# Memory value pages on the scalar engine's queue, next-tile scores at the end of the iteration, memory row turns at later items

## The diff under test

Value page loads move from SyncE's program to ScalarE's, except the first four; the ScalarE program issues four of them per iteration, behind the exponentials and two key-page copies. The scores of tile j+1 are computed at the end of iteration j and no longer at the start of iteration j+1; in odd iterations the fourth key page is turned ahead of them. ScalarE takes its exponentials ahead of its first two key-page copies, and copies the sample scores out behind the exponentials of the next iteration. The turn of the second memory row tile moves from item 15 to item 17 of its group, with its high and low halves at 18 and 19 (16 and 17 before); the high and low halves of the first tile move one item earlier.

```diff
+        def memory_value_page(e, n):
+            if n >= 4:
+                e.wait_ge(sem("mvs_lo"), upto("mvs_lo", n - 3))
+            e.dma_start(mvpage[:, n % 4, :, :],
+                        io["cache_mem_v"][0, n % DEC_B, :, n // DEC_B, :].rearrange("(c p) d -> p c d", p=P)
+                        ).then_inc(sem(f"mvb_ld{n % 4}"), 16)
...
# SyncE
             for n in range(4):
-                memory_value_page(n)
+                memory_value_page(e, n)
...
             for n in range(DEC_B, MH * DEC_B):
                 memory_key_page(n)
-                memory_value_page(n - 4)
 
             e.wait_ge(sem("ms_qk"), MH)
             C.load(e, 0)
-            for n in range(MH * DEC_B - 4, MH * DEC_B):
-                memory_value_page(n)
             C.load(e, 1)
...
# TensorE, items
                 if L == NI1 + 11:
                     NM.pe_turn(e, 0, lambda j: memx[:, j, :])
-                if L == NI1 + 15:
+                if L == NI1 + 17:
                     e.wait_ge(sem("nm_lo"), upto("nm_lo", 1))
                     NM.pe_turn(e, 1, lambda j: memx[:, j, :])
...
# TensorE, memory loop
             for j in range(NB + 2):
                 keys = DEC_B + 4 * j
-                if 1 <= j < NB:
-                    memory_scores(j)
                 if j < NB - 2:
                     turn_memory_keys(keys)
                     turn_memory_keys(keys + 1)
...
                 if j >= 2:
                     memory_values(j - 2, 1)
-                if j < NB - 2:
+                if j % 2 == 1 and j < NB - 2:
+                    turn_memory_keys(keys + 3)
+                if j + 1 < NB:
+                    memory_scores(j + 1)
+                if j % 2 == 0 and j < NB - 2:
                     turn_memory_keys(keys + 3)
                 if j % 2 == 0 and j < NB:
                     sample_memory_turn(j // 2)
...
# ScalarE, items
-                if L in (NI1 + 12, NI1 + 16):
-                    NM.act_hi(e, int(L == NI1 + 16))
+                if L in (NI1 + 11, NI1 + 18):
+                    NM.act_hi(e, int(L == NI1 + 18))
...
# ScalarE, memory loop
-                if j < NB - 2:
-                    memory_keys(keys)
-                    memory_keys(keys + 1)
                 if j < NB:
                     e.wait_ge(sem("ma_nm"), upto("ma_nm", j + 1))
...
                     x.then_inc(sem("ma_exp"), 1)
+                if 2 <= j < NB and j % 2 == 0:
+                    sample_scores_out(hh)
+                if j < NB - 2:
+                    memory_keys(keys)
+                    memory_keys(keys + 1)
+                if j < NB - 1:
+                    for n in range(4 * j + 4, 4 * j + 8):
+                        memory_value_page(e, n)
...
-                if j % 2 == 1 and j < NB - 2:
-                    sample_scores_out(hh + 1)
...
# VectorE, items
-                if L in (NI1 + 13, NI1 + 17):
-                    NM.dve_lo(e, int(L == NI1 + 17))
+                if L in (NI1 + 12, NI1 + 19):
+                    NM.dve_lo(e, int(L == NI1 + 19))
```

More of the change, by code:

```diff
@@ L820, in memory_key_page @@
                             ).then_inc(sem(f"mkb_ld{n % MKR}"), 16)
[L822 to L827, removed]
             for n in range(DEC_B):
```

## What the kernel has to compute

```python
def memory_kv(mem, g_src, w_kv, k_g):
    b, m, _ = mem.shape
    mk, mv = jnp.split(rms_norm(mem, g_src) @ w_kv, 2, axis=-1)
    mk = rms_norm(mk.reshape(b, m, MEM_HEADS, MEM_HEAD_DIM), k_g)
    return mk, mv.reshape(b, m, MEM_HEADS, MEM_HEAD_DIM)

def memory_sublayer(h, mk, mv, g, w_q, q_g, w_o):
    b, t, _ = h.shape
    q = rms_norm((rms_norm(h, g) @ w_q).reshape(b, t, MEM_HEADS, MEM_HEAD_DIM), q_g)
    logits = jnp.einsum('bthd,bmhd->bhtm', q, mk, preferred_element_type=jnp.float32) * MEM_SCALE
    p = jax.nn.softmax(logits, axis=-1).astype(mv.dtype)
    o = jnp.einsum('bhtm,bmhd->bthd', p, mv).reshape(b, t, MEM_HEADS * MEM_HEAD_DIM)
    return h + (o @ w_o).astype(h.dtype)
```

## The kernel as it stood

| | |
|---|---|
| median of 3 runs | 1904.49 us (1899.93 to 1910.47) |
| profiled execution, its own time | 1900.16 us |
| span of the profiled execution | 1898.4 us |
| mean granted TensorE clock | 0.955 |
| TensorE matmul busy | 1741.5 us (92%) |
| VectorE busy | 1115.7 us (59%) |
| ScalarE busy | 812.9 us (43%) |
| GpSimd busy | 732.3 us (39%) |
| chain that ended last | PE 70%, DVE 13%, ACT 6%, issue 4%, POOL 2%, DMA 2%, SPq 2% |
| key and value pages | 64 DMAs of 256 KB; 4.7 and 4.8 us from issue to landing |

### Profiler output for the unedited kernel

The page is one execution under the profiler, slowest core; times in us unless marked ns, Lnnn a source line. Parts: engine busy times, 40 slices in busy tenths (PEclk is TensorE's granted clock), DMA queues, the critical chain, the costliest instruction groups (busy, mean ns, idle before and its releaser), DMA issues.

```text
span 1898.4 us, 33808 instructions
## 1 busy us (share of the span) xinstructions
PE 1741.5 (92%) x13803; PEld 1189.1 (63%) x13803; DVE 1115.7 (59%) x1901; ACT 812.9 (43%) x1475; POOL 732.3 (39%) x705
## 2 busy tenths in 40 slices
PE   6889999998677889999977899899999999999998
PEld 3443345444344555444557644688888888898998
DVE  4845556688597875356645417788887878400000
ACT  5444468745633774342245505544444444210100
POOL 3131145798451110310022415666666666502200
PEclk9989999999897999999968999899999999999999
DMA  7030112111434110301054311221212113221201
GB/s 223 5 97 27 47 42 66 67 54 42 166 112 148 51 46 1 109 1 34 12 172 129 113 28 76 58 68 46 67 46 63 50 47 104 91 95 36 98 33 30
DMA packets 136548, 132.75 MB, mean 70 GB/s; under 512 B 15358, under 2 KB 109630, under 8 KB 136356
## 3 DMA queue, kind: packets, MB, share of 16 engines
q1 hardware_dynamic: 131466, 126.13, 21.1%
q10 hardware_dynamic: 4928, 4.46, 0.7%
HBM read 114.58 MB, written 15.98 MB: 69 GB/s over the span
## 4 chain that ended last, share of the span: by engine, by line
PE 70%; DVE 13%; ACT 6%; issue 4%; POOL 2%; DMA 2%; SPq 2%; ACTq 0%; DVEq 0%; POOLq 0%
PE PS L1521 22%; PE PS L937 5%; PE PS L938 5%; PE PS L939 5%; PE PS L1578 4%; PE PS L1579 4%; PE PS L1580 4%; ACT arena L1594 2%; ACT arena L1651 2%; PE PS L1076 2%; PE PS L1077 2%; PE PS L1078 2%; PE PS L1225 2%; PE PS L1237 1%; PE PS L1035 1%
## 5 line engine op out<-in xcount | busy, mean ns | idle before, releaser
L1521 PE MATMUL PS<-arena 128*128 128x272 f16 (+1 forms) x3696 | 430.6, 280 | 5.3 <-issue 5.3
L1521 PEld LDWEIGHTS PS<-arena 128*128 128x128 f16 (+1 forms) x3696 | 362.5, 98 | 73.4 <-issue 5.6
L1594 ACT ACTIVATE arena<-PS 128x512 f16<-128x512 f32 (+13 forms) x380 | 190.6, 529 | 259.1 <-PE PS L939 93.8
L368 POOL TENSOR_TENSOR arena<-arena 128x512 bf16<-128x512 f32 (+2 forms) x152 | 166.3, 1130 | 248.8 <-ACT arena L359 248.5
L1594 ACT ACTIVATE arena<-arena 128x512 f16<-128x512 f32 (+5 forms) x214 | 135.7, 657 | 233.8 <-PE PS L1521 117.4
L937 PE MATMUL PS<-arena 128*128 128x512 f16 (+3 forms) x656 | 233.4, 365 | 2.5 <-DVE arena L2538 1.4
L938 PE MATMUL PS<-arena 128*128 128x512 f16 (+3 forms) x656 | 232.8, 364 | 0.0
L939 PE MATMUL PS<-arena 128*128 128x512 bf16 (+3 forms) x656 | 232.5, 364 | 0.0
L1578 PE MATMUL PS<-arena 128*128 128x256 f16 (+1 forms) x792 | 216.0, 273 | 1.4 <-POOL arena L915 1.0
L1580 PE MATMUL PS<-arena 128*128 128x256 bf16 (+1 forms) x792 | 215.9, 273 | 0.0
L1579 PE MATMUL PS<-arena 128*128 128x256 f16 (+1 forms) x792 | 215.9, 273 | 0.0
(11 more groups left out here) (343 smaller groups left out, 3708.5 us busy)
## 6 DMA issues: line engine op xcount, KB each, us to landing
arena<-w_gu SPq DMA_DIRECT2D x44, 512.0 KB, 4.8
arena<-w_down SPq DMA_DIRECT2D x8, 1408.0 KB, 8.3
arena<-w_in SPq DMA_DIRECT2D x8, 1024.0 KB, 5.0
arena<-w_kv_mem SPq DMA_DIRECT2D x8, 1024.0 KB, 5.2
arena<-cache_mem_k SPq DMA_DIRECT2D x32, 256.0 KB, 4.7
arena<-cache_mem_v SPq DMA_DIRECT2D x32, 256.0 KB, 4.8
arena<-w_in SPq DMA_DIRECT2D x24, 256.0 KB, 3.8
arena<-x_prompt SPq DMA_DIRECT2D x9, 512.0 KB, 6.6
```

Of the source, the lines that this page charges most:

```text
L368: x = e.tensor_tensor(w_lo[self.slot(n)][:, 4 * half + k, 0:width], wst[half][:, k, 0:width], w_hi[self.slot(n)][:, 4 * half + k, 0:width] ...
L1521: mm = e.matmul(PS[:, product_bank(f, i) + c, 0:TC], w[:, i, k], s[i][:, q, c, :], start=first, stop=last)
L1594: e.activation(out, in_, ACT.Copy, **kw).then_inc(sem(name), 1)
```

## Measured

About level: a run takes 0.47% less time than it did.

The kernel after takes 1894.02 us (median of 17 runs, 1888.55 to 1904.11) against 1904.49 us before (17 runs, 1898.69 to 1914.79): ratio 0.9953, 95% interval 0.9935 to 0.9972. That is 10.5 us by the medians and 5 to 12 us by the interval; 22 us were forecast.

The account below looks back on a forecast made before the run. TensorE was taken to set the end. Loop gains 11 + 6 - 2 + 2 = 17 us, plus 5 us in the items, made 22 us: 1904.5 to 1882 us, range 1867 to 1896.

Parts of the forecast that it names:

- the DMA wait goes, worth 11 us: Memory loop: with value pages on ScalarE's queue, nearly all of TensorE's 12.1 us of key-page waits go; 11 us booked.
- the sample scores' wait, worth 6 us: Memory loop: 8.0 us of sample scores waiting for VectorE's key-page split; next tile's scores between them save 6 us.
- ScalarE pays 2 us for the issues: Memory loop: 28 DMA issues cost ScalarE 11 us in all; as it has slack, 2 us charged.
- the rival in which it stands 3 us per iteration for GpSimd: Memory loop: ScalarE waits for GpSimd's split in seven iterations, plus 11 us of issues: 32 us lost, 1914 us; slower 0.04.
- 2 us for the other small waits: Memory loop: TensorE's other small waits were counted as a gain of 2 us.
- the item stretch, worth 5 us: Item stretch: two items more cover TensorE's wait for the second memory turn; 5 of 8.2 us idle counted as gain.

## Afterwards

### Why the prediction missed by half

The forecast was 22 us, of which 17 in the memory loop and 5 in the item stretch. Measured are 10.5 us by the medians and 5 to 12 by the interval (1904.49 to 1894.02 us, ratio 0.9953). The measured time still lay at the edge of the range, but by terms that missed to both sides: the queue, booked with 11 us, gave 13 us in the memory loop; the new order, booked with 6 us, cost 6 us; the item edits, booked with 5 us, gave nothing. The steps that failed are those of the order and of the item edits.

**The main cause of what was measured.** The queue is the whole gain, and the new order (the next tile's scores at the end of the iteration, ScalarE's exponentials ahead of its first key-page copies) takes part of it back. With the value pages alone moved to ScalarE's queue the memory loop fell from 126.3 to 113.2 us. With the new order on top of the queue it took 119.4 us, and 119.5 us in a second kernel that had both; with the order undone but all else of the change in place, 113.7 us. As whole kernels, side by side on one chip, 1895.36 us with queue and order (ratio to before 0.9944 to 0.9984), 1887.73 us with queue and item edits (0.9876 to 0.9933). Without the other queue the order gave nothing either: 1906.51 us, loop 127.2 us. So the order, booked as a gain of 6 us, costs 6 us in the loop.

**How the order costs it.** Not through waits: TensorE is idle 21.6 us of the loop with the order and 21.5 us without. The same matmuls are busy 97.8 us with it and 92.3 us without, because the granted clock is 0.79 and 0.85. The clock has the levels 1.2 and 2.4 GHz (0.5 and 1.0), so (1 - 0.79) x 2 x 119.4 = 50 us of the loop ran at half clock with the order, and (1 - 0.85) x 2 x 113.7 = 34 us without. Before the change it was (1 - 0.78) x 2 x 126.3 = 56 us. With the order four of the eight stretches at half clock lasted about 7 us (one: 1005 to 1012 us at 0.51, TensorE busy 6.80 of 7.00); without it one of six did, and four lasted about 3.5 us. Most began behind a hole of one to five microseconds, but not all: in the kernel after one began at 1046.1 us, with TensorE busy 14.27 of the 14.50 us from 1031.0 us on. The lower clock shows over all executions and not only in the traces: over the whole kernel it was 0.947 to 0.956 in 29 executions with queue and order, and 0.956 to 0.962 in 12 with the queue and the old order.

What half clock costs depends on the work that falls into it. In these traces products of 8 columns began 25 ns apart at full clock and 27 ns apart at half, products of 128 columns 56 and 107 ns, products of 256 columns 109 and 213 ns. By a count over the traces about 200 matmuls of 128 and 256 columns ran at half clock in the loop with the order, about 120 without it; by those steps that is an estimated 16 and 11 us of extra time, most of the difference between the busy times.

A kernel with the order, but with the fourth key page and the turn of the sample probabilities ahead of the scores in every iteration, had 113.8 us at 0.84 and again 21.5 us idle. Three kernels at 113 to 114 us and two at 119 to 120 us, all with 21 to 23 us idle, show that the clock makes the difference between them. It is the order on top of the queue that does this: with the order alone the loop's clock was 0.81, above the 0.78 before, TensorE was busy 92.8 us and idle 34.4 us, as the wait for key pages grew from 12.1 to 23.1 us. Why one order holds the half clock longer than another is not settled.

The Trainium skill, "TensorE: Matmul & The Clock Gate", section "A second HAM failure mode: psum-queue depth-cycling", describes a kernel whose frequent short pauses between groups of matmuls let the clock swing between its two levels and lowered its throughput, while its median matmul kept the time of full clock. This trace agrees as to the swing: the clock fell eight times in the loop after, and no hole there was longer than 4.75 us. That kernel cycles through PSUM buffers; no run here shows that these play a part.

**Step: the DMA wait goes, worth 11 us.** Right about the wait, which was 12.1 us and is 0 with the other queue. Wrong to book it in full: with the queue alone idle time fell by 6.4 us only (29.1 to 22.7), as VectorE then held TensorE up longer (key page turns 4.9 to 8.5 us, turn of the sample probabilities 1.9 to 5.1 us). The rest of that kernel's 13.1 us, 6.7 us, is busy time (97.2 to 90.5 us) at a clock of 0.86 for 0.78, which the sum had no term for. That the amount came out near is luck: two misses of about 6 us cancelled.

The cause was as read: the key page stood behind a value page that waited for GpSimd. The Trainium skill, "Trainium Kernel Development and Optimization", section "Key Constraints", says that DMAs issued from several engines share the same 16 DMA engines and that this only saves issue time. Here it also took away a wait in program order: 12.1 us of TensorE's time, where one issue takes 0.37 us. The measurement decides.

**Step: the sample scores' wait, worth 6 us.** The wait itself went as forecast, 8.0 to 1.5 us. But a schedule that moves scores away from one place leaves another bare: before, the scores of the next tile ran between the turn of the sample probabilities and their product with the values, and covered the high half on ScalarE and the low half on VectorE. After, that product waits 9.1 us for VectorE (before, it waited 0.3 us in all). In waits the trade is slightly lost: 6.5 us less at the sample scores, 9.5 us more at this product. ScalarE's and VectorE's rows after show the chain (start us, us):

```profile
1000.86 0.60 ACT L1593 ACTIVATE arena<-PS 128x512 f16<-128x512 f32 x1 [2.03 <-PE PS L1326]
1001.35 2.18 ACT L1593 ACTIVATE arena<-arena 128x512 f16<-128x512 f32 x4
1003.43 0.26 ACT L1593 ACTIVATE arena<-PS 128x128 f16<-128x128 f32 x1
1005.49 0.47 ACT L1931 ACTIVATE arena<-PS,arena 128x256 f32<-128x256 f32 x1 [1.79 <-DVE arena L2590]
1005.53 0.37 ACTq L648 DMA_DIRECT2D arena<-cache_mem_v  x1
...
1003.73 0.29 DVE L2634 TENSOR_TENSOR arena<-PS,arena 128x128 bf16<-128x128 f32 x1 [1.55 <-ACT arena L1593]
1003.94 1.21 DVE L2588 TENSOR_REDUCE arena<-PS 128x4 f32<-128x1024 f32 x1
```

The high half (1003.43) stands behind the key page that is now turned after the scores, and behind four value page copies. VectorE's low half follows (1003.73), and only behind that, in its fixed order, the row maximum of the next tile (1003.94), whose scores had ended at 1000.4 us; so the exponentials start at 1005.49 us, and most of the head start of the scores is lost too.

**Step: ScalarE pays 2 us for the issues; the rival in which it stands 3 us per iteration for GpSimd.** The rival, 32 us and 1914 us, did not come: the loop with the queue alone is 13.1 us shorter. ScalarE's busy time in the loop stayed (68.6 before, 69.1 after), and in the kernel after the rows show its issues (ACTq, 0.37 us) running beside its exponentials, with none of its instructions held up by an issue. Part of the rival is real with the queue alone: there seven of ScalarE's instructions waited behind its issues, 6.6 us in all and at most 1.7 us at once, while TensorE's idle time fell all the same.

**Step: 2 us for the other small waits.** TensorE's waits apart from those at the key page turns, the sample scores and the sample values came to 3.8 us before and 3.2 us after, so this term was 0.6 us.

**Step: the item stretch, worth 5 us.** Wrong: worth nothing. With the item edits alone the kernel took 1902.33 us (ratio 0.9992, 0.9965 to 1.002), and the stretch from the last convolution product to the state transposes took 130.2 us for 129.8. The wait of 8.8 us at the second row turn went, and at the item turns TensorE waited 10.2 us for GpSimd and 7.0 us for VectorE, where it had waited 6.6 us for GpSimd and 2.8 us for ScalarE. Its idle time in the stretch was 20.3 us before and 20.2 us with the item edits. The prediction had seen the row that said so, VectorE busy 9.04 and GpSimd 8.41 of 10.00 us while TensorE stood, and discounted too little: a hole in TensorE's row is no gain while the engines that feed it are full.

**What is left open.** The loop explains 6.9 us of the medians' 10.5 us. The start of the loop lay between 952.0 and 965.4 us over the traces, with 953.3 before and 954.0 after, so the other 3.6 us are within that spread.

### What to carry to other kernels

When two kinds of transfer share one queue and one of them waits for a slow consumer, give each its own queue; then count what the next waits will be before booking the whole wait. When work is moved to fill one hole, look for the chain it used to cover at its old place, and follow the high-half, low-half path over every engine's fixed order. On TensorE compare busy time and granted clock of a stretch beside the idle time: two schedules with the same idle time differed by 6 us here. And look at what runs at half clock: here the 8-column products lost 6% by it, and those of 128 and 256 columns took nearly twice the time.

### What the runs showed of the hardware

The kernel after, in one fall of the clock and just behind it (the clock is 0.51 from 1005 to 1012 us and 1.00 from 1012 to 1016 us): the first two lines are nine matmuls apart, and so are the last two.

```profile
1009.22 0.31 PE L1396 MATMUL PS<-arena 128*128 128x128 f16 x1
...
1010.18 0.31 PE L1396 MATMUL PS<-arena 128*128 128x128 f16 x1
...
1012.14 0.22 PE L1396 MATMUL PS<-arena 128*128 128x128 f16 x1
...
1012.64 0.22 PE L1396 MATMUL PS<-arena 128*128 128x128 f16 x1
```

Nine matmuls of 128 columns take 0.96 us at half clock and 0.50 us at full clock. Of the 8-column products ahead of them, 39 took 0.98 us (1004.14 to 1005.12 us) up to the fall and the next 39 took 1.04 us (1005.20 to 1006.24 us): half clock cost them 6%.

All kernels run the same instructions up to the items of the input projection, yet the stretch from 211 to 227 us came out in two ways. Before (above) and with the queue alone (below):

```profile
211.00:227.00 16.00, 13.25 (x52) 4.84 (x52) 7.89 (x26) 5.34 (x9) 0.00 (x0) 1.00 0.32 91
```

```profile
211.00:227.00 16.00, 15.56 (x32) 4.49 (x32) 3.79 (x8) 3.09 (x8) 0.00 (x0) 0.56 0.22 59
```

The same 64x264 products took 408 ns at the median in one and 644 ns in the other, and the state transposes came at 485.8 and 493.0 us. So the level that the clock happens to have ahead of the edits moves a run by some microseconds (7.2 us here), against 10.5 us for this whole change; the length of the edited stretch told kernels apart where single times did not.
